# Third expert matrix issued from ScalarE's own DMA queue instead of SyncE's

## The chip, the cores and the metric

One core of one Trainium2 chip. The metric is the device time of one execution in microseconds (us). Engines are named TensorE (PE), VectorE (DVE), ScalarE (ACT), GpSimd (POOL) and SyncE (SP). SP only issues transfers; 16 DMA engines carry them out.

## The reference

A transformer layer over two sequences (4 and 8 tiles of 128 tokens, model width 1024), all in float32: a projection, bidirectional retention beside latent attention, an output projection, and then a mixture of 32 experts of which each token takes two. The change touches only the experts. Tokens are sorted by expert into blocks of at most 128 rows, and each block takes the three matrices of its expert:

```
def expert_block(args):
    xb, e = args
    return (jax.nn.silu(xb @ w_g[e]) * (xb @ w_u[e])) @ w_d[e]

y_pad = lax.map(expert_block, (x_pad.reshape(nb, MOE_BLOCK, D), blk_e)).reshape(P, D)
contrib = (y_pad[dest] * flat_w[order][:, None]).astype(h.dtype)
```

w_g and w_u are 1024 x 512, w_d is 512 x 1024, so each is 2 MB and a block needs 6 MB of weights. Matrices 0, 1 and 2 below are gate (w_g), up (w_u) and down (w_d); the third matrix is down.

## The kernel before

The kernel mixes the tokens first (phases project, latent, mix, up to about 865 us) and then runs the expert blocks (`phase_experts`), one block n after another, n = 0 to 2 * last + 1. Blocks go in pairs: n = 2r + half. The first pair is written out, pairs 1 to last - 1 are a hardware loop with the register r, and the last pair is written out again with final set. Each engine has its own program, and they meet at semaphores.

For each matrix there are two places in SBUF, one for even and one for odd blocks (`ex.raw[half][m]`). A product in full precision is made of three passes (`three_passes`, L96 to L98), so a landed matrix is split: ACT writes the rounded upper part (`ex.upper`, L1871, one place for each m), DVE subtracts it and leaves the remainder where the landed matrix was (`ex.lower`, L1876). So a place is free only when TensorE is through with that block's product.

TensorE, in step n: the gate product of n (sets s_gate), the up product of n (s_up), turning of the next block's rows (L2497), three quarters of the down product of n - 1, turning of the hidden rows of n (`turn_hidden`, L2527, which needs DVE's L2662 of n), the last quarter of the down product of n - 1 (s_y = n).

ACT, in step n: upper part of gate (`split(0)`), upper part of the rows (L2578), upper part of up (`split(1)`), its half of taking out the down product of n - 2 (`take_y`, L2585, waits for s_y at n - 1), then `late` for n - 1: upper part of down and of the hidden rows (L2595); at the end the silu of n (L2615). In the very last block `take_y` stands ahead of `split(1)`. DVE, in step n: remainder of gate, `hidden(n - 1)` (L2662), remainder of the rows (L2648), remainder of up, its half of `take_y` (L2655), then remainder of the hidden rows (L2666) and of down for n - 1.

SP issues all weights of block 2 on, in the order gate(n), up(n), down(n - 1), each after the product that frees its place: s_gate, s_up or s_y at n - 1. GpSimd gathers each block's rows and adds its results to x_mid in HBM by indirect transfers in a queue of its own (L2392, L2401); `take_y` also waits for the earlier of these (s_store) and for the gate column (s_copied). At the end SP fetches x_mid, ACT and DVE normalise it (L2622 to L2700), and SP stores it.

Of the kernel before, what the change touches and what calls it, by code (L numbers as in the profile page):

```python
# [1773 lines left out]
NE, NG, EPG = 32, 4, 8  # L1774
# [48 lines left out]
class Experts:  # L1823
# [39 lines left out]
    def load(self, sp, w_exp, e, m, half):  # L1863

        sp.dma_start(self.raw[half][m][:, 0:4096], w_exp[m][e]).then_inc(self.s_raw[half][m], 16)
# [408 lines left out]
def phase_experts(nc, block, sems, split, plain, acc, ex, w_exp, h_rows, table, s_tick, x_mid, g_final, out, s_normed, count_blocks,  # L2274
# [4 lines left out]
    with ExitStack() as ctx:  # L2279
# [8 lines left out]
        blocks, n_pairs = ex.blocks, ex.n_pairs  # L2288
# [11 lines left out]
        s_gate, s_up, s_y = ex.s_gate, ex.s_up, ex.s_y  # L2300
# [17 lines left out]
        def last_pair(eng):  # L2318
            return eng.value_load(n_pairs[0:1, 1:2], min_val=0, max_val=(MORE + 1) // 2) + (NE // 2 - 1)
# [14 lines left out]
        @block.sync  # L2334
        def _(sp):
            sp.wait_ge(s_normed, TILES)
            sp.dma_start(g_row[:], g_final.partition_broadcast(P)).then_inc(s_const, 16)

            def load(n, half, pieces):
                e = expert(n)  # L2340
                for m in pieces:
                    sp.wait_ge(ex.used(m), n - 1)
                    ex.load(sp, w_exp, e, m, half)

            def expert(n):
                return n if isinstance(n, int) else sp.value_load(blocks[0:1, 0, bass.ds(n, 1)], min_val=0,
                                                                  max_val=NE - 1)

            def step(r, half):
                n = 2 * r + half  # L2350
                load(n, half, (0, 1))
                load(n - 1, 1 - half, (2,))

            load(2, 0, (0, 1))
            step(1, 1)
            sp.wait_ge(ex.s_pairs, 1)
            last = last_pair(sp)
            with sp.Fori(2, last) as r:
                for half in range(2):
                    step(r, half)  # L2360
            for half in range(2):
                step(last, half)
            load(2 * last + 1, 1, (2,))
            for half in range(2):
                sp.wait_ge(s_store[half], 16 * last)

            def fetch(j):
                sp.dma_start(x_place[j // 2][:, span(j)].rearrange("p (t n) -> p t n", t=2),
                             x_mid[2 * j:2 * j + 2].rearrange("t p n -> p t n")).then_inc(s_xmid[j], 16)

            def keep(i):
                sp.wait_ge(s_out, i + 1)
                sp.dma_start(out[order[i]], x_sum[order[i]]).then_inc(s_kept, 16)

            for j in (2, 3, 0, 1):
                fetch(j)
            sp.wait_ge(s_gate, 2 * last + 2)
            for j in (4, 5):
                fetch(j)
            for i in range(TILES):  # L2380
                keep(i)
            sp.wait_ge(s_kept, 16 * TILES)
            sp.wait_ge(s_late_out, 32)
# [187 lines left out]
        def _(act):  # L2571
            def split(j, r, half):
                ex.upper(nc.scalar, j, r, half)
# [6 lines left out]
            def take_y(n, r, half):  # L2580

                act.wait_ge(s_y, n + 1)
                act.wait_ge(s_copied, n + 1)
                act.wait_ge(s_store[half], 16 * r)
                nc.scalar.activation(y_sb[half][:, 0:512], py[:, 0:512], ACT.Copy,  # L2585
                                     scale=gate[half][:, 0:1]).then_inc(s_ya, 1)

            def late(r, half, first):

                n = 2 * r + half  # L2590
                split(2, r, half)
                act.wait_ge(s_ht, n + 1)
                if not first:
                    act.wait_ge(s_y, n)
                nc.scalar.copy(hT_hi[:], ph[:]).then_inc(s_hhi, 1)  # L2595

            def step(r, half, final):
                n = 2 * r + half
                again = not (isinstance(r, int) and n == 0)
                if again:  # L2600
                    split(0, r, half)
                rows_hi(n)
                if final and half:
                    take_y(n - 2, r - 1, half)
                if again:
                    split(1, r, half)
                if isinstance(r, int):
                    if n:
                        late(0, 0, True)
                else:  # L2610
                    if not (final and half):
                        take_y(n - 2, r - 1, half)
                    late(r if half else r - 1, 1 - half, False)
                act.wait_ge(s_gate, n + 1)
                nc.scalar.activation(act_g[:], pg[:], ACT.Silu).then_inc(s_silu, 1)  # L2615

            last = each_block(act, step)
            act.wait_ge(s_eps, 1)
            nc.scalar.activation(root[:, TILES + 2:], eps[:], ACT.Sqrt, bias=eps[:])
# [218 lines left out]
```

## Time and profile before

| | |
|---|---|
| median of 3 runs | 1498.81 us (1496.68 to 1499.14) |
| the profiled execution | 1496.44 us, span 1494.6 us |
| share of the span busy: PE, DVE, ACT, POOL | 93%, 73%, 57%, 26% |
| mean granted clock of TensorE | 0.975 |
| DMA traffic | 329.12 MB, mean 220 GB/s |

The page divides the span into 40 slices; the expert blocks fill the slices from the 24th on. In the rows a line of a timeline is: start in us, duration in us, engine and source line, operation, what it writes and reads, and in brackets the idle time of the engine ahead of it with what ended it. SPq is SP's sequencer issuing a transfer. plain, even_lo, split, odd_rest, odd_gate and shared are the SBUF areas in which the places of the matrices lie.

### The profile page before, as it was taken

To read this page: it belongs to the slowest core of one execution; us is meant where nothing else is said; L and a number is where in the kernel's file an instruction comes from. 1 tells how busy PE (TensorE), PEld (TensorE's weight loads), DVE (VectorE), ACT (ScalarE), POOL (GpSimd) and SP (SyncE) were. 2 spreads that over 40 slices of the span, in tenths; PEclk is the share of its full clock that TensorE was granted. 3 is DMA by queue.
4 is the path that set the end of the run, shared out by engine and by line. 5 is a ranking of instruction groups with operands and counts; after the bars stand their busy time and mean duration, and the time that the engine had idled before them with its cause. 6 is when DMAs were issued, how large, how long until landed. Compare 5 with 4: busy or idle time off the path is not lost.

```text
span 1494.6 us, 23102 instructions
## 1 busy us (share of the span) xinstructions
PE 1394.5 (93%) x8472; PEld 1152.7 (77%) x8472; DVE 1085.8 (73%) x1526; ACT 857.6 (57%) x1028; POOL 390.8 (26%) x282
## 2 busy tenths in 40 slices
PE   5999899999999999998999679999999999999983
PEld 4788788888877788787888568888888877777771
DVE  4766776444558677773666778999998888888876
ACT  5644353334456555553444447777777777777764
POOL 2000111111143000000222234665543333333431
PEclk9999999999999999999999879999999999999996
DMA  8344431222131110114666559999999999999987
GB/s 279 103 159 143 145 106 53 107 81 82 65 95 48 57 58 29 29 57 136 218 246 231 198 176 356 391 388 393 393 393 389 381 369 374 374 379 377 375 283 291
DMA packets 63242, 329.12 MB, mean 220 GB/s; under 512 B 11862, under 2 KB 18406, under 8 KB 50882
## 3 DMA queue, kind: packets, MB, share of 16 engines
q1 hardware_dynamic: 45906, 278.60, 49.0%
q0 software_dynamic: 17264, 49.56, 10.9%
q8 instruction: 45, 0.74, 0.2%
q14 instruction: 27, 0.22, 0.0%
HBM read 285.06 MB, written 51.80 MB: 225 GB/s over the span
## 4 chain that ended last, share of the span: by engine, by line
PE 32%; DMA 13%; issue 3%; DVE 3%; ACT 3%; SPq 0%; POOLq 0%; POOL 0%; DVEq 0%; ACTq 0%
PE acc L96 10%; PE acc L98 9%; PE acc L97 9%; DMA plain<-in_w_gate 8%; DMA odd_gate<-in_w_gate 3%; ACT shared L1871 2%; PE acc L2497 1%; PE acc L2527 1%; PE acc L2075 1%; DMA s_h_rows<-plain 1%; DVE split L1876 1%; PE acc L2086 1%; DVE plain L2662 0%; DVE plain L2700 0%; DMA plain<-s_h_rows,plain 0%
## 5 line engine op out<-in xcount | busy, mean ns | idle before, releaser
L96 PE MATMUL acc<-shared,split 128*128 128x512 f32 x936 | 376.1, 402 | 6.8 <-DVE split L1876 3.5
L98 PE MATMUL acc<-shared,split 128*128 128x512 f32 x936 | 367.6, 393 | 0.0
L1876 DVE TENSOR_TENSOR even_lo<-plain,shared 128x4096 fp32r<-128x4096 f32 x48 | 211.7, 4420 | 7.0 <-ACT shared L1871 5.9
L96 PEld LDWEIGHTS acc<-shared,split 128*128 128x128 f32 x936 | 177.7, 190 | 43.7 <-DVE split L1876 3.7
L96 PE MATMUL pa<-shared,a_xT_hi 128*128 128x512 f32 (+1 forms) x480 | 193.6, 403 | 16.5 <-DVE a_w_lo L737 14.2
L98 PEld LDWEIGHTS acc<-shared,split 128*128 128x128 f32 x936 | 176.9, 189 | 38.2
L1871 ACT CAST shared<-plain 128x4096 fp32r<-128x4096 f32 x48 | 174.3, 3634 | 36.3 <-DMA plain<-in_w_up 13.9
L98 PE MATMUL pa<-shared,a_xT_lo 128*128 128x512 f32 (+1 forms) x480 | 186.9, 389 | 0.0
L97 PE MATMUL acc<-even_lo,split 128*128 128x512 f32 x384 | 150.6, 392 | 0.0
L1876 DVE TENSOR_TENSOR split<-odd_rest,shared 128x4096 fp32r<-128x4096 f32 x31 | 137.1, 4422 | 6.1 <-ACT shared L1871 5.8
L2392 POOL DMA_INDIRECT plain<-s_h_rows,plain x32 | 133.1, 4158 | 21.9 <-issue 12.4
L1871 ACT CAST shared<-odd_rest 128x4096 fp32r<-128x4096 f32 x31 | 112.7, 3634 | 25.9 <-DMA odd_rest<-in_w_up 13.8
L2401 POOL DMA_INDIRECT s_x_mid<-plain x30 | 48.3, 1611 | 280.7 <-DVE plain L2655 279.1
L96 PEld LDWEIGHTS pa<-shared,a_xT_hi 128*128 128x128 f32 x480 | 91.3, 190 | 36.2 <-issue 11.6
L97 PE MATMUL acc<-shared,split 128*128 128x512 f32 x304 | 119.0, 391 | 0.0
L97 PE MATMUL pa<-a_w_lo,a_xT_hi 128*128 128x512 f32 (+1 forms) x288 | 111.2, 386 | 0.0
L98 PEld LDWEIGHTS pa<-shared,a_xT_lo 128*128 128x128 f32 x480 | 91.3, 190 | 17.6
L97 PE MATMUL acc<-split 128*128 128x512 f32 x248 | 97.3, 392 | 0.0
L97 PEld LDWEIGHTS acc<-even_lo,split 128*128 128x128 f32 x384 | 72.9, 190 | 14.3
L1531 ACT CAST c_pT_hi<-pa 128x512 fp32r<-128x512 f32 x80 | 44.7, 589 | 64.4 <-PE pa L1363 61.2
L97 PE MATMUL pa<-shared,a_xT_hi 128*128 128x512 f32 x192 | 75.6, 394 | 0.0
L2425 POOL COPY plain<-plain 128x1 f32<-128x1 f32 x28 | 74.6, 2664 | 0.0
(352 smaller groups left out, 2741.2 us busy)
## 6 DMA issues: line engine op xcount, KB each, us to landing
plain<-in_w_gate SPq DMA_DIRECT2D x16, 2048.0 KB
plain<-in_w_up SPq DMA_DIRECT2D x16, 2048.0 KB
plain<-in_w_down SPq DMA_DIRECT2D x16, 2048.0 KB
odd_rest<-in_w_down SPq DMA_DIRECT2D x16, 2048.0 KB
odd_gate<-in_w_gate SPq DMA_DIRECT2D x16, 2048.0 KB, 19.8
odd_rest<-in_w_up SPq DMA_DIRECT2D x16, 2048.0 KB, 20.7
a_x_turned<-in_x_turned SPq DMA_DIRECT2D x24, 512.0 KB, 3.5
a_x_row<-in_x SPq DMA_DIRECT2D x12, 512.0 KB, 5.0
```

The costliest lines, as they stand in the source:

```text
L96: pe.matmul(out, st_hi, mv_hi, start=first, stop=False)
L97: pe.matmul(out, st_hi, mv_lo, start=False, stop=False)
L98: return pe.matmul(out, st_lo, mv_hi, start=False, stop=last)
L1531: nc.scalar.copy(pT3_hi[:, at:at + 4, j * P:(j + 1) * P], pt[:, c * 512:(c + 1) * 512].rearrange("p (k i) -> p k i", k=4)).then_inc(s_phi, 1)
L1871: eng.copy(self.w_hi[m], self.raw[half][m][:, 0:4096]).then_inc(self.s_whi[m], 1)
L1876: eng.tensor_tensor(self.w_lo[half][m], self.raw[half][m][:, 0:4096], self.w_hi[m].bitcast(F32), ALU.subtract).then_inc(self.s_wlo[m], 1)
L2075: ins = pe.transpose(pt[:, k * P:(k + 1) * P], x2[:, half, k:D:KD], ident[:])
L2086: ins = pe.matmul(pr[some, 0:NG + NE], hT[:, k * P + some.start:k * P + some.stop], w_r[:, k, :], start=k == 0, stop=k == KD - 1, tile_pos ...
L2392: pool.indirect_dma_start(out=xg[half][:], out_offset=None, in_=h_rows, in_offset=bass.IndirectOffsetOnAxis(ap=index, axis=0), bounds_chec ...
L2401: pool.indirect_dma_start(out=x_rows, out_offset=bass.IndirectOffsetOnAxis(ap=index, axis=0), in_=y_sb[half][:], in_offset=None, bounds_ch ...
L2425: nc.gpsimd.tensor_copy(gate[half], lists[:, n, 1:2].bitcast(F32)).then_inc(s_copied, 1)
L2497: ins = pe.transpose(px[:, k * P:(k + 1) * P], xg[half][:, k:D:KD], ident[:])
```

## The change

The loads of the third matrix of blocks 2 on leave SP's program. ACT issues them in its own queue, right behind `take_y`, with the expert's number loaded into a register of its own and the same wait on s_y, which `take_y` has met already. SP issues gate and up alone.

```
-            def load(n, half, pieces):
+            def load(n, half):
                 e = expert(n)
-                for m in pieces:
+                for m in range(2):
                     sp.wait_ge(ex.used(m), n - 1)
                     ex.load(sp, w_exp, e, m, half)
...
             def step(r, half):
                 n = 2 * r + half
-                load(n, half, (0, 1))
-                load(n - 1, 1 - half, (2,))
-
-            load(2, 0, (0, 1))
+                load(n, half)
+
+            load(2, 0)
             step(1, 1)
...
-            load(2 * last + 1, 1, (2,))
...
+            def load_third(n, half):
+
+                e = act.value_load(blocks[0:1, 0, bass.ds(n, 1)], min_val=0, max_val=NE - 1)
+                act.wait_ge(s_y, n - 1)
+                ex.load(act, w_exp, e, 2, half)
...
                 if final and half:
                     take_y(n - 2, r - 1, half)
+                    load_third(n, half)
                 if again:
                     split(1, r, half)
...
                     if not (final and half):
                         take_y(n - 2, r - 1, half)
+                        load_third(n, half)
                     late(r if half else r - 1, 1 - half, False)
```

## Rows read from the trace of the kernel before

**Rows 1.** The page, busy time, share of the span and instructions of each engine.

```profile
PE 1394.5 (93%) x8472; PEld 1152.7 (77%) x8472; DVE 1085.8 (73%) x1526; ACT 857.6 (57%) x1028; POOL 390.8 (26%) x282
```

**Rows 2.** Windows: length, busy us of each engine, granted clock, DMA share, GB/s.

```profile
1060.00:1105.00 45.00, 45.00 (x213) 37.69 (x212) 41.05 (x22) 34.56 (x20) 23.80 (x7) 1.00 1.01 394
...
1195.00:1240.00 45.00, 43.48 (x202) 35.65 (x201) 37.36 (x20) 33.51 (x20) 18.48 (x9) 1.00 0.99 372
```

**Rows 3.** Timeline of SP's issues in the expert blocks.

```profile
905.48 0.33 SPq L1865 DMA_DIRECT2D plain<-in_w_down  x1
...
1070.84 0.33 SPq L1865 DMA_DIRECT2D odd_gate<-in_w_gate  x1
...
1106.35 0.33 SPq L1865 DMA_DIRECT2D odd_gate<-in_w_gate  x1
...
1173.50 0.33 SPq L1865 DMA_DIRECT2D odd_rest<-in_w_down  x1
1178.95 0.33 SPq L1865 DMA_DIRECT2D odd_gate<-in_w_gate  x1
1184.25 0.33 SPq L1865 DMA_DIRECT2D odd_rest<-in_w_up  x1
...
1405.23 0.33 SPq L1865 DMA_DIRECT2D odd_gate<-in_w_gate  x1
...
1437.57 0.33 SPq L1865 DMA_DIRECT2D odd_rest<-in_w_down  x1
```

**Rows 4.** Tile odd_gate, 880 to 920 us.

```profile
DMA to landing us min/median/max: 7.8/7.8/7.8
```

**Rows 5.** Tile odd_gate, 1300 to 1340 us.

```profile
DMA to landing us min/median/max: 21.2/21.2/21.2
```

**Rows 6.** Tile odd_rest, 1300 to 1340 us (the up matrix).

```profile
DMA to landing us min/median/max: 23.0/23.0/23.0
```

**Rows 7.** Chain that ended last: start, us, what.

```profile
1367.49 21.18 DMA odd_gate<-in_w_gate
...
1396.72 0.69 DVE plain L2662
```

**Rows 8.** Timelines of ACT, DVE and PE, 1399 to 1417 us.

```profile
1401.79 3.64 ACT L1871 CAST shared<-plain 128x4096 fp32r<-128x4096 f32 x1 [1.47 <-DMA plain<-in_w_down]
...
1399.08 4.43 DVE L1876 TENSOR_TENSOR split<-odd_rest,shared 128x4096 fp32r<-128x4096 f32 x1 [0.49 <-ACT shared L1871]
...
1405.12 0.39 PE L97 MATMUL acc<-split 128*128 128x512 f32 x1
...
1416.61 0.75 PE L2527 MATMUL acc<-plain 128*128 128x128 f32 x4 [1.11 <-DVE plain L2662]
```

**Rows 9.** DMA queues and issues, 1000 to 1100 us: packets, MB, share; landing last.

```profile
q1 hardware_dynamic: 2357, 34.31, 83.7%
q0 software_dynamic: 1596, 4.59, 17.6%
...
odd_gate<-in_w_gate SPq DMA_DIRECT2D x3, 2048.0 KB, 16.2
...
plain<-s_h_rows,plain POOLq DMA_INDIRECT x6, 14.7
```

**Rows 10.** Timeline of ACT where it enters its loop.

```profile
894.17 3.63 ACT L1871 CAST shared<-plain 128x4096 fp32r<-128x4096 f32 x1 [0.40 <-issue]
```

**Rows 11.** Timeline of SP at the end, four fetches in a row.

```profile
1447.87 2.08 SPq L2368 DMA_DIRECT2D plain<-s_x_mid  x4
```

**Rows 12.** Timeline of POOL, two register loads and a direct load.

```profile
1394.96 0.60 POOL L2408 DMA_DIRECT2D plain<-s_table  x1 [3.18 <-issue]
```

**Rows 13.** Timelines of DVE and PE in a block bound by TensorE.

```profile
937.24 0.68 DVE L2662 TENSOR_TENSOR plain<-plain,acc 128x512 f32<-128x512 f32 x1
...
938.93 0.63 PE L2527 MATMUL acc<-plain 128*128 128x128 f32 x4
```

**Rows 14.** Timeline of ACT in the last block.

```profile
1438.03 3.62 ACT L1871 CAST shared<-odd_rest 128x4096 fp32r<-128x4096 f32 x1
```

## Prediction, made before the changed kernel was run

> **What bounds the kernel now.** I read the page first: TensorE is busy for 93% of the span [rows 1], so a change of a few transfers can only matter where TensorE waits. The windows come next. From about 925 us the kernel is in the expert blocks, and there two things are full at once: at 1060 to 1105 us TensorE is busy for all 45 us and the DMA share is 1.01; at 1195 to 1240 us the DMA share is still 0.99, but TensorE has lost 1.5 of 45 us [rows 2]. So the stretch begins bound by TensorE and ends bound by the DMA engines. SP's issues give the size of it. Two blocks take 1106.35 - 1070.84 = 35.51 us, so one takes 17.75 us; from 1106.35 to 1405.23 us there are 16 blocks in 298.88 us, so one takes 18.68 us [rows 3].
>
> The time from issue to landing shows the same thing as a growing backlog: a gate matrix of an odd block takes 7.8 us at 893 us [rows 4], 16.2 us in the middle [rows 9], and 21.2 us at 1330 us [rows 5], where an up matrix takes 23.0 us [rows 6]. Up to about 1100 us TensorE asks for a block each 17.75 us and the DMA engines need more than that, so each request waits longer. At about 21 us the latency stops growing, because now TensorE waits. The chain of waits says for which load: gate matrix, 21.18 us from issue to landing, then ACT's rounded copy, DVE's remainder, DVE's product L2662, and TensorE's turning of the hidden rows [rows 7]. That last step idles 1.11 us for L2662 at 1416 us [rows 8]. The third matrix is nearly as late: ACT waits 1.47 us for it at 1401.79 us [rows 8]. All three are kept waiting by one queue that is served in order.
>
> **The change, part by part.** (1) *30 waits and issues leave SP*, the first at 905.48, the last at 1437.57 us [rows 3]. SP had waited for the same event that now releases ACT's half of the product (s_y at n - 1), and gate, up and third were already in the order in which their places come free, so nothing in SP's queue was held back by the third one: 0 us.
>
> (2) *ACT gets a register load, one wait that is already met, and one DMA issue, per block.* The trace has no such pair on ACT. Nearest rows: ACT enters its loop with one register load at the cost of 0.40 us of "issue" [rows 10]; SP's four fetches take 2.08 us, so an issue is at most 0.52 us [rows 11]; GpSimd needs 3.18 us ahead of its small direct load, for two register loads, and 0.60 us for the issue [rows 12]. From below it is 0, if ACT's sequencer does it while its half of taking out the product still runs. I take 0.4 + 0.3 = 0.7 us, near ACT's and SP's own rows; GpSimd's 3.8 us is the upper end. What hides it: in the part bound by the DMA, ACT waits 1.47 us for the third matrix at just this place, and that wait goes. In the early part, the 0.7 us pass through ACT's copy of the hidden rows to DVE, whose L2662 ends at 937.92 us while TensorE comes to it at 938.93 us [rows 13]: 1.0 us of slack, so 0.7 us are hidden. With that cover gone, each block would lose what is over 1.0 us. In the last block the issue stands ahead of the copy of the up matrix at 1438.03 us [rows 14], after a wait for TensorE and on the path to the end: **+0.7 us**, once.
>
> (3) *The third matrix no longer queues behind gate and up; it shares the engines with them.* A block needs 18.68 us of the DMA engines, so one matrix with its part of the row traffic counts as s = 6.23 us. If an engine takes the two queues in turn, the third matrix gets half, lands 12.5 us after its issue and not after about 20 as gate does, so it is early by some 8 us that nobody needs. Gate and up pay for it. Call the work in SP's queue W when the third matrix is issued (time 0). Gate is issued at 5.45, up at 10.75 [rows 3]. Up to 12.45 SP's queue works at half rate, then in full to 18.68, then again at half.
> - Gate: W - 2.7 + 6.23 left at 5.45; W left at 12.45; W - 6.23 left at 18.68. It lands at 18.68 + 2 (W - 6.23), a latency of 13.2 + 2 (W - 6.23).
> - Up: lands at 31.13 + (W - 6.23), a latency of 20.4 + (W - 6.23).
>
> The chain allows gate the 21.2 us of now [rows 5], so W = 10.2. Up then takes 24.4 us; it takes 23.0 now, and DVE is through with it at 1403.51 us, where TensorE's first product with it comes at about 1405.0 [rows 8]: 1.5 us of room, so it fits just. At a gate issue the two queues then hold 10.2 - 2.7 + 6.23 = 13.7 and 3.5, together 17.2 us of work, where one queue holds 21.2 us. The DMA engines are full in both kernels, so at any time the same work has been delivered; the kernel that can live with a smaller backlog is further back in its blocks. TensorE would stand **4.0 us** behind at the end of the stretch, and meet its limit two or three blocks earlier than at 1106 us. Ends: 0, if the engines serve the queues by age; 6.2 us, if the third matrix goes first altogether (W = 8.0 by the same working, a backlog of 15.0).
>
> What the rows say of the sharing: a gather of rows in GpSimd's queue lands after 14.7 us, a gate matrix in SP's after 16.2 us, with 17.6% and 83.7% of the engines [rows 9]; so the queues are served beside each other, though this doesn't give their weights. The Trainium skill (DMA: Bandwidth & Descriptors, "Queues, rings and completion order") says that each engine goes round the queues in which it has work, packet by packet. By that rule the term is the one with halves, 4.0 us; by service in order of age it would be 0.
>
> Sum: 4.0 + 0.7 = **+4.7 us**. The profiled execution took 1496.44 us with a span of 1494.6, 2.4 us under the median of the runs, 1498.81; on the median it is 1498.8 + 4.7 = **1503.5 us**. Within 0.2% (3 us) a change can't be told from none.
>
> **Rivals.** *A: hidden anyway.* The third matrix's early landing lets ACT run 0.8 us ahead, DVE begins the remainder of gate sooner, and gate and up have room that I don't see; or the queues are served by age. Then 0 to 2 us, 1499 to 1501 us. For it: how close together the waits for all three matrices are. Against: the chain goes by gate alone [rows 7].
>
> *B: faster.* At 1060 to 1105 us the engines move 394 GB/s, at 1195 to 1240 us 372 GB/s, at a share of 1.01 and 0.99 [rows 2]: as busy, and with 5% less moved. If that is lost where one transfer of SP's queue follows another, a second queue could fill it. All of it back makes every block one of 17.75 us: 16 x 0.93 = 14.9 us less, with 0.7 for the tail 1484.6 us. It decides from a third of it on (4.7 of 14.9 us); half of it gives 1496 us. Against it: the DMA share is full already, so there are no idle engines to give work to. The Trainium skill (same page, "Issuing engines are not separate DMA queues") says that transfers from several issuing engines run on the same 16 DMA engines and that only issue time is saved. By that rule this rival is empty.
>
> *C: ACT becomes the bound.* At 3.8 us for a register load and an issue, 2.8 us pass the slack of 1.0 us in each block: blocks of 20.5 us against 17.75 to 18.68, some 70 us in all, 1570 us. GpSimd's row speaks for it, ACT's and SP's against.
>
> **Chances.** The forecast (3 to 7 us slower) 0.43; A 0.28; B 0.25; C 0.04. Slower by over 0.2%: 0.43 + 0.04 = 0.47. Same: A's 0.28, and I leave it there. Faster: 0.25. Cases of both signs stand in the range: 1489 us is B with about 80% of the lost rate back, 1509 us is the forecast with its upper end of 6.2 us and some 3 us more for an issue that costs a little over 1 us. The forecast's own range is 1501 to 1507.
>
> **What would show it.** Third matrix: landing some 12 us after issue, and ACT's wait for it gone. Gate: latency again about 21 us and ACT waiting for it; up: about 24 us and the largest wait. Blocks of 18.7 us beginning near 1080 us; 370 to 380 GB/s as before. The issue on ACT: 0.3 us, with the copy behind `take_y` starting 0.7 us later against it than before, where neither waits for data. I am wrong if the rate in GB/s moves (B, or its opposite, two streams of large packets that disturb each other), or if the third matrix lands after 20 us (A).

## The result, and the profile after

The changed kernel takes 1505.61 us, median of 7 runs (1502.8 to 1510.02), where the kernel before takes 1498.81 us beside it (7 runs, 1496.68 to 1500.36). The ratio is 1.0051 [1.0036, 1.0066]: it is **slower by 6.8 us**. The forecast was +4.7 us. Direction and size hold, and the change is well under 1% of the time; the place where the time is lost is another one than forecast, as the views below show.

The profiled execution took 1505.95 us with a span of 1503.8 us, 9.2 us more than the one before. Executions of one and the same kernel differ by up to 7 us here, so the medians carry the size and the profile the place. Its lines are renumbered: the turning of the rows is L2495 (it was L2497), the gather L2390 (L2392), the scatter L2399 (L2401), ACT's half of `take_y` L2583 (L2585), DVE's L2661 (L2655), DVE's hidden product L2668 (L2662), the turning of the hidden rows L2525 (L2527).

The page of the changed kernel, the chain that ended last by line:

```profile
DMA plain<-s_h_rows,plain 16%; PE acc L96 7%; PE acc L98 6%; PE acc L97 6%; PE acc L2495 1%; POOL s_x_mid L2399 1%; DVE split L1876 1%; DVE even_lo L1876 1%; ACT shared L1871 1%; POOL plain L2423 1%; PE acc L2075 1%; DMA s_h_rows<-plain 1%;
```

The busy times are those of [rows 1] within 5 us. New is the head of the chain: 16% of the span is transfers from s_h_rows, the gathers of a block's rows in GpSimd's queue. It was a gate matrix in [rows 7]. The list of DMA issues of the page (KB each, median us to landing) says why no matrix stands there:

```profile
plain<-in_w_gate SPq DMA_DIRECT2D x16, 2048.0 KB, 14.8
plain<-in_w_up SPq DMA_DIRECT2D x16, 2048.0 KB, 18.3
...
plain<-in_w_down ACTq DMA_DIRECT2D x15, 2048.0 KB, 15.2
```

A gate matrix lands after 14.8 us and up after 18.3 us, against 21.2 and 23.0 us in [rows 5, 6]. These two have room now, and ACT waits for neither. What has none stands in the waits of the changed kernel, 880 to 1450 us (us in total, times, longest):

```profile
ACT shared L1871 <- issue: 17.6, 31, 0.7
PE acc L2495 <- DMA plain<-s_h_rows,plain: 17.0, 16, 3.8
```

TensorE waits 16 times, 17.0 us, for gathered rows; the wait for the hidden product is down to one, of 2.9 us. In the kernel before it was the reverse: its waits at the same place, 900 to 1450 us, are

```profile
PE acc L2527 <- DVE plain L2662: 10.4, 16, 1.1
```

with no wait for rows at all. ACT has no wait for a weight matrix left; its idle time ahead of the upper parts is 31 times "issue", its own new issues. The DMA view of 1120 to 1340 us (queues, q1 being SP's, q0 GpSimd's, q10 the new one of ACT: packets, MB, share of 16 engines; then issues: median us to landing) of the changed kernel:

```profile
q1 hardware_dynamic: 3396, 49.45, 54.4%
q10 hardware_dynamic: 1689, 24.63, 28.8%
q0 software_dynamic: 3405, 9.02, 16.5%
...
s_x_mid<-plain POOLq DMA_INDIRECT x12, 16.4
plain<-s_h_rows,plain POOLq DMA_INDIRECT x11, 23.9
```

and the same view of the kernel before:

```profile
q1 hardware_dynamic: 5084, 74.03, 84.8%
q0 software_dynamic: 3350, 8.97, 15.6%
...
s_x_mid<-plain POOLq DMA_INDIRECT x12, 13.2
plain<-s_h_rows,plain POOLq DMA_INDIRECT x12, 16.9
```

The traffic is the same, 83.1 against 83.0 MB. A gather takes 7.0 us longer, a scatter 3.2 us longer. How that reaches TensorE is seen in the chain of the changed kernel (start, us, what):

```profile
1155.42 1.16 PE acc L2495 x8
...
1165.16 0.75 DVE plain L2661
...
1166.90 1.61 POOL s_x_mid L2399
1168.87 24.23 DMA plain<-s_h_rows,plain
1193.14 1.16 PE acc L2495 x8
```

Taking out a product (L2661) releases the scatter; GpSimd issues the gather behind it, in the same queue; TensorE turns the rows the moment they land, 24 us later. This closed loop takes 37.7 us for two blocks (1193.14 - 1155.42), of which 13.5 us lie between the turning and the gather's issue (1168.87 - 1155.42). At the pace of the early blocks, 35.5 us for two, that leaves 22.0 us for a gather; one that lands after 16.9 us has 5 us to spare, one of 24 us sets the pace.

How much room the loop leaves isn't fixed, though, for a small copy of GpSimd's (L2423) stands between scatter and gather. It takes 0.78 us in most blocks from 1019 us on, but 4.4 to 5.0 us in those from 929 to 1001 us. It is slow where VectorE has begun its work on the hidden rows (L2672, with the remainder L1876 right behind it) before the copy begins. Then the copy ends when that remainder does (987.25 and 987.22 us below); where the copy begins first, as at 1130.54 us with L2672 at 1130.72 us, it is short. GpSimd, VectorE and TensorE of the changed kernel where it stalls for the first time:

```profile
982.45 4.80 POOL L2423 COPY plain<-plain 128x1 f32<-128x1 f32 x1
987.41 5.08 POOL L2390 DMA_INDIRECT plain<-s_h_rows,plain  x1 [0.16 <-issue]
...
982.80 4.42 DVE L1876 TENSOR_TENSOR split<-odd_rest,shared 128x4096 fp32r<-128x4096 f32 x1
...
987.75 1.16 PE L2495 MATMUL acc<-plain 128*128 128x128 f32 x8 [0.23 <-DMA plain<-s_h_rows,plain]
```

In such a block the gather is issued 17.8 us after the turning (987.41 - 969.61), so 17.7 us are left for it. The gather of 969.48 us lands after 18.2 us, and TensorE waits for it. The kernel before has the same slow copy up to 1106 us; there the gather is issued 17.1 us after the turning, TensorE turns the rows 18.4 us after that without a wait, and they land after 14.7 us. Later its copy takes 0.77 us, TensorE comes to the rows 22 us after the issue, and they land after 16.9 us. So what the third queue uses up is a reserve of 3.7 us early and of 5 us later.

SP's gate issues give the size, block by block:

```profile
875.45 0.33 SPq L1865 DMA_DIRECT2D plain<-in_w_gate  x1
...
982.24 0.34 SPq L1865 DMA_DIRECT2D plain<-in_w_gate  x1
...
1337.18 0.33 SPq L1865 DMA_DIRECT2D odd_gate<-in_w_gate  x1
1360.57 0.34 SPq L1865 DMA_DIRECT2D plain<-in_w_gate  x1
...
1413.83 0.33 SPq L1865 DMA_DIRECT2D odd_gate<-in_w_gate  x1
```

The 29 blocks are 6 of 17.80 us on the mean (to 982.24), 19 of 18.68 us (to 1337.18), one of 23.39 us, and 3 of 17.75 us: 538.4 us. In the kernel before they are 13 of 17.77 us and, by [rows 3], 16 of 18.68 us: 529.9 us. The slow blocks are as long as before. The 8.5 us come from stalling at 982 us where it was 1106 us (three more slow blocks, 3 x 0.91 = 2.7 us), and from the block of 23.39 us, which is 5.6 us longer than a free one; 0.2 us is left. That block is one event of this loop: TensorE waits 3.78 us for a gather that was issued behind a table load in the same queue and took 25.70 us, and runs at a lower clock after the wait:

```profile
1346.23 1.28 PE L2495 MATMUL acc<-plain 128*128 128x128 f32 x8 [3.78 <-DMA plain<-s_h_rows,plain]
...
1346.00:1351.00 5.00, 4.77 (x18) 4.03 (x19) 2.21 (x4) 4.02 (x3) 1.25 (x1) 0.66 1.01 379
```

The second line is a window, with columns as in [rows 2]. The granted clock is 0.66 there, against 1.00 before the wait: for most of these 5 us TensorE runs at the lower of its two levels (1.2 and not 2.4 GHz), with products 0.43 us apart that are 0.23 us apart otherwise. By 5.0 x 0.34 this costs some 1.7 us, an estimate, so the event is 3.8 us of waiting and most of the rest is clock. In e12 below a block of 20.47 us stands at the same place. After it the last three blocks run at full pace. Windows (columns as in [rows 2]) of the changed kernel:

```profile
925.00:1100.00 175.00, 170.70 (x798) 140.99 (x797) 154.88 (x77) 129.51 (x76) 89.34 (x30) 1.00 1.00 383
1120.00:1340.00 220.00, 211.88 (x987) 174.26 (x986) 189.80 (x96) 159.74 (x94) 92.57 (x36) 1.00 1.00 378
```

and of the kernel before:

```profile
925.00:1100.00 175.00, 175.00 (x831) 146.76 (x830) 159.88 (x81) 132.62 (x79) 105.95 (x30) 1.00 1.01 390
1120.00:1340.00 220.00, 213.41 (x992) 174.85 (x990) 190.63 (x93) 160.43 (x95) 83.35 (x37) 1.00 1.00 377
```

TensorE loses 4.3 us in the first window, where it lost nothing before; in the second both kernels are bound by the DMA engines and move the same 377 or 378 GB/s. The clock is 1.00 in all four, so apart from the one event above the difference isn't one of clock.

Last, the new issue on ACT, in the block at 958 us:

```profile
958.90 0.69 ACT L2583 ACTIVATE plain<-acc,plain 128x512 f32<-128x512 f32 x1 [1.81 <-PE acc L98]
959.67 0.34 ACTq L1865 DMA_DIRECT2D odd_rest<-in_w_down  x1
960.11 3.64 ACT L1871 CAST shared<-plain 128x4096 fp32r<-128x4096 f32 x1 [0.52 <-issue]
```

The issue itself takes 0.34 us and ACT is idle for 0.52 us; the copy starts 1.21 us after `take_y`, where it was 0.59 us before: 0.62 us more.

### The profile page after: what moved, and what is told of

Its sections match the earlier page's. It is cut to its first block, busy times and chain, and to the rows that moved or that the text cites. A ratio compares the mean times of both kernels' runs of the same rounds, so it can differ in the third digit from the quotient of the medians.

```text
span 1503.8 us, 23112 instructions
## 1 busy us (share of the span) xinstructions
PE 1397.4 (93%) x8472; PEld 1153.9 (77%) x8472; DVE 1083.5 (72%) x1526; ACT 857.5 (57%) x1029; POOL 386.1 (26%) x282
## 4 chain that ended last, share of the span: by engine, by line
PE 23%; DMA 17%; issue 5%; DVE 4%; POOL 2%; ACT 1%; POOLq 0%; SPq 0%; ACTq 0%; DVEq 0%
DMA plain<-s_h_rows,plain 16%; PE acc L96 7%; PE acc L98 6%; PE acc L97 6%; PE acc L2495 1%; POOL s_x_mid L2399 1%; DVE split L1876 1%; DVE even_lo L1876 1%; ACT shared L1871 1%; POOL plain L2423 1%; PE acc L2075 1%; DMA s_h_rows<-plain 1%; PE acc L2086 1%; PE acc L2525 1%; DVE plain L2661 0%
## 5 line engine op out<-in xcount | busy, mean ns | idle before, releaser
L1876 DVE TENSOR_TENSOR even_lo<-plain,shared 128x4096 fp32r<-128x4096 f32 x48 | 211.0, 4418 | 10.4 <-ACT shared L1871 10.2
L96 PE MATMUL pa<-shared,a_xT_hi 128*128 128x512 f32 (+1 forms) x480 | 194.4, 405 | 14.8 <-DVE a_w_lo L737 12.5
L1876 DVE TENSOR_TENSOR split<-odd_rest,shared 128x4096 fp32r<-128x4096 f32 x31 | 136.9, 4417 | 7.2 <-ACT shared L1871 7.0
L2390 POOL DMA_INDIRECT plain<-s_h_rows,plain x32 | 136.3, 4258 | 22.4 <-issue 12.8
L2399 POOL DMA_INDIRECT s_x_mid<-plain x30 | 48.3, 1612 | 293.8 <-DVE plain L2661 292.3
L98 PEld LDWEIGHTS pa<-shared,a_xT_lo 128*128 128x128 f32 x480 | 91.8, 191 | 17.7
L2576 ACT CAST split<-acc 128x512 fp32r<-128x512 f32 x64 | 34.6, 590 | 83.5 <-PE acc L2495 83.5
## 6 DMA issues: line engine op xcount, KB each, us to landing
plain<-in_w_gate SPq DMA_DIRECT2D x16, 2048.0 KB, 14.8
plain<-in_w_up SPq DMA_DIRECT2D x16, 2048.0 KB, 18.3
odd_gate<-in_w_gate SPq DMA_DIRECT2D x16, 2048.0 KB, 14.7
odd_rest<-in_w_up SPq DMA_DIRECT2D x16, 2048.0 KB, 18.5
plain<-in_w_down ACTq DMA_DIRECT2D x15, 2048.0 KB, 15.2
```

Source lines behind the costliest of these rows:

```text
L96: pe.matmul(out, st_hi, mv_hi, start=first, stop=False)
L98: return pe.matmul(out, st_lo, mv_hi, start=False, stop=last)
L1876: eng.tensor_tensor(self.w_lo[half][m], self.raw[half][m][:, 0:4096], self.w_hi[m].bitcast(F32), ALU.subtract).then_inc(self.s_wlo[m], 1)
L2390: pool.indirect_dma_start(out=xg[half][:], out_offset=None, in_=h_rows, in_offset=bass.IndirectOffsetOnAxis(ap=index, axis=0), bounds_chec ...
L2399: pool.indirect_dma_start(out=x_rows, out_offset=bass.IndirectOffsetOnAxis(ap=index, axis=0), in_=y_sb[half][:], in_offset=None, bounds_ch ...
L2576: nc.scalar.copy(xT_hi[:, b * 512:(b + 1) * 512], px[:, b * 512:(b + 1) * 512]).then_inc(s_xhi, 1)
```

## The experiments

Theory G after the first look: the third queue delays GpSimd's packets, gathers come late, and that is the loss. Rivals: ACT's issue costs the time (I); the smaller backlog that gate and up can bear costs it, as the prediction had it (W); the time is bound to come back wherever a gap is closed, since another part of the same starved queues is late next (L).

### What ACT's issue costs

**e1**: the kernel before, and ACT gets the register load, the waits and a transfer of 64 bytes at the place of the new issue. The weights stay with SP.

```
+            def idle_issue(n):
+                e = act.value_load(blocks[0:1, 0, bass.ds(n, 1)], min_val=0, max_val=NE - 1)
+                act.wait_ge(s_y, n - 1)
+                act.wait_ge(s_dummy, 16 * (n - 2))
+                act.dma_start(dummy[bass.ds(e, 1), :], ident_row).then_inc(s_dummy, 16)
...
                         take_y(n - 2, r - 1, half)
+                        idle_issue(n)
```

> The kernel before (SP issues all three matrices), with ACT made to load the expert's register and to issue a transfer of 64 bytes (HBM to HBM, nobody reads it) at the place where the changed kernel issues the third matrix. So it has ACT's work without the second stream of large packets. Theory G (the changed kernel loses its time because the row gathers get a smaller share of the DMA engines): gathers land after 14 to 17 us as before, no waits of TensorE for them, and the time is 0 to +1 us against before. Rival (ACT's issue is the cost): +4 us or more, with L2662 late by what ACT loses. Rival of the prediction (gate and up delayed): 0 to +1 us too.

Measured: 1501.91 us, 1.0028 [1.0015, 1.0041], +4.2 us. Its issue is dearer than the one it stands for (0.54 us of ACT's sequencer and 0.8 to 0.9 us of idle ACT, against 0.34 and 0.52), and it shows: early blocks take 17.93 us, not 17.77. The copy behind it starts 0.88 us later against `take_y` than before. That is less than the 1.0 us of slack that the prediction read in [rows 13], and it is not hidden, so the slack is smaller than that. Of the loss 2.1 us stand in the blocks and 1.7 us in the tail of the profiled execution. Gathers land after 14.8 us and scatters after 13.0, and no wait for rows appears.

**e7**: the same, leaner, with a fixed destination and one wait less.

```
-                act.wait_ge(s_y, n - 1)
-                act.wait_ge(s_dummy, 16 * (n - 2))
-                act.dma_start(dummy[bass.ds(e, 1), :], ident_row).then_inc(s_dummy, 16)
+                act.wait_ge(s_dummy, 16 * (n - 2))
+                act.dma_start(dummy[0:1, :], w_exp[2][e][0:1, 0:16]).then_inc(s_dummy, 16)
```

> As the first run with ACT's work alone, but with the same number of waits and a fixed destination (64 bytes of the expert's third matrix, read by nobody), since that run's work took ACT 0.8 to 0.9 us in each block against 0.5 to 0.6 in the changed kernel. If what was over the 1.0 us of slack cost it 2 us in the early blocks, this one takes them in 17.75 us, and is +0.5 to +2 us against before. If ACT's issue costs the kernel 4 us by another way, it stays at +4.

Measured: 1501.84 us, 1.0021 [1.0011, 1.0032], +3.0 us, with 0.75 us of idle ACT per issue, a copy that starts 0.85 us later, and early blocks of 17.89 us. It was expected at 0.5 to 2 us, with blocks of 17.75 us. Both dummies cost ACT more than the real issue does, so their 3 to 4 us are no price for it. A direct test was needed.

**e12**: the changed kernel, with the load put behind `late`'s copy of the hidden rows instead of ahead of the copy of down. ACT's sequencer then does it while a copy of 3.6 us still runs.

```
                         take_y(n - 2, r - 1, half)
-                        load_third(n, half)
                     late(r if half else r - 1, 1 - half, False)
+                    if not (final and half):
+                        load_third(n, half)
```

> The changed kernel with the third matrix issued by ACT behind the copy of the hidden rows, 4.7 us later, where ACT waits for TensorE anyway, in all but the last block. If ACT's issue time is part of the loss, this takes it away, and if the third matrix is early by 5 us, nothing is lost by the delay: the time falls by 1 to 3 us against the changed kernel. Theory G (the share of GpSimd's queue) expects gathers to stay near 24 us and waits near 17 us, so no more than 2 us of change, as the same bytes share the engines, only later.

Measured: 1504.44 us, 1.0044 [1.0032, 1.0056], +6.7 us on its own chip. Timeline of ACT in e12, then its waits, 880 to 1450 us:

```profile
1069.10 3.63 ACT L1871 CAST shared<-plain 128x4096 fp32r<-128x4096 f32 x1
1069.43 0.34 ACTq L1865 DMA_DIRECT2D odd_rest<-in_w_down  x1
```

```profile
PE acc L2495 <- DMA plain<-s_h_rows,plain: 18.6, 20, 2.5
```

The issue at 1069.43 us lies under the copy of down; ACT's idle time from issues falls to 0.9 us in all. It comes 0.92 us after `take_y` and not some 5 us, as was expected: ACT's sequencer reaches it while the copy still runs. The loss stays, +6.7 of +6.8 us, and TensorE still waits 18.6 us for rows.

One number seems to speak against G: gathers land after 20.3 us, not near 24. But they are issued later against their scatter, since GpSimd's copy takes the long time in every block of e12 (start, us):

```profile
1167.16 4.55 POOL L2423 COPY plain<-plain 128x1 f32<-128x1 f32 x1
1171.88 5.08 POOL L2390 DMA_INDIRECT plain<-s_h_rows,plain  x1 [0.16 <-issue]
```

From the scatter's issue (1166.13 us) to the gather's landing (1192.26 us) it is 26.1 us in e12 and 26.2 us in the changed kernel (1166.90 to 1193.10), where the kernel before has some 19. This sum is what the third queue lengthens, whenever the gather is issued. For I the medians alone don't decide: the intervals of e12 and of the changed kernel leave room for 2 or 3 us. The profiles say more. The early blocks of the changed kernel are as short as before, but ACT's issue isn't without effect in them: it stands in the chain at 977 us, ahead of the first stall, as it begins VectorE's remainder later and with it ends GpSimd's slow copy later. The gather is issued 17.8 us after the turning, where it is 17.1 us in the kernel before and in e12. With these 0.7 us of room given back, e12 stalls at 999 us and not at 982. That is one slow block, 0.9 us; with the 0.6 us of the tail it makes some 1.5 us for I, an estimate. The rest of the loss is there without ACT's issue time.

### Giving the gathers room

**e2**: the changed kernel, with the gather for block n + 3 issued ahead of the scatter of n - 1, in the loop (blocks 3 to 29). Nothing but GpSimd's order changes.

```
-                pool.wait_ge(s_xt, 2 * n + 2)
-                settle_waits(pool, s_tick)
-                gather_rows(half, lists[:, n + 2, 0:1])
+                if n < NE - 5:
+                    pool.wait_ge(s_xt, 2 * n + 4)
+                    settle_waits(pool, s_tick)
+                    gather_rows(1 - half, lists[:, n + 3, 0:1])
```

> The changed kernel with each row gather of blocks 3 to 29 issued ahead of the scatter of the block before, some 11 us sooner; nothing else changes. Theory G: TensorE's waits for gathered rows (17 us in all) go, although gathers still take 20 to 25 us to land; the blocks of 18.7 us begin later, and the time falls by 4 us or more against the changed kernel, to about that of before (1496 to 1502 us). The prediction's own step (gate and up bind through their shared queue at a backlog of 17 us): waits for gathers go, waits of ACT for gate and up come in their place, and the time stays near 1503 us. Rival (ACT's issue or a lower DMA rate): no change against the changed kernel.

Measured: 1508.17 us, 1.0067 [1.0051, 1.0083], +10.5 us. The waits for rows are gone but for one of 7.3 us in block 30, which this edit leaves in the old order, and the stall begins at 1073 us, not 982. The profiled stretch from the first to the last gate issue is 530.1 us, that of the kernel before 529.9 and of the changed kernel 538.4. So the late rows are what lengthened the stretch. But from the last gate issue to the end it is 98.0 us, where it was 89.4, and the time rises, against the 4 us or more that G expected it to fall.

**e3**: the same edit in the kernel before.

> The kernel before with the same earlier gathers. Theory G: gathers were never waited for there, so 0 within 2 us; the weights' queue stays the limit (gate 21 us from issue to landing). If it is faster by over 3 us, GpSimd's order cost time before too, by a way that no row shows.

Measured: 1499.12 us, 1.0011 [1.0001, 1.002]. Where the rows weren't late, having them earlier is worth nothing. So the order by itself gains nothing and costs at most 0.2%.

**e5**: e2 with the last blocks treated the same way, so that all gathers of blocks 3 to 31 go early; GpSimd's last steps are written out.

```
-                pool.wait_ge(s_xt, 2 * n + 2)
+                pool.wait_ge(s_xt, 2 * n + 4)
                 settle_waits(pool, s_tick)
-                gather_rows(half, lists[:, n + 2, 0:1])
+                gather_rows(1 - half, lists[:, n + 3, 0:1] if n < NE - 5 else late[0][:, 0:1])
```

> The changed kernel with all gathers of blocks 3 to 31 ahead of the scatter of the block before; the run before with earlier gathers left out the last two, and its last issue of a gate matrix came 530.1 us after the first (538.4 in the changed kernel, 529.9 in the kernel before), but it then waited 7.3 us for the rows of block 30. (GpSimd's loop for the last blocks is written out for the 32 blocks of this input.) Theory G (the changed kernel's loss in the stretch of blocks is the wait for gathered rows, and nothing else): no wait for rows, the time 1497 to 1502 us, 4 us or more under the changed kernel, and over before by no more than the 0.7 us of the tail and a little for gate and up. Rival (what the earlier gathers gave is always lost again, because the DMA work is the same and the backlog decides): it stays at 1503 to 1508 us, with the wait at another place.

Measured: 1505.3 us, 1.0044 [1.0028, 1.006], +6.5 us. Waits of e5, 880 to 1450 us:

```profile
POOL s_x_mid L2399 <- DMA s_x_mid<-plain: 199.3, 18, 14.9
...
ACT shared L1871 <- DMA odd_rest<-in_w_up: 32.4, 10, 3.5
```

and its median landings, 1120 to 1340 us:

```profile
plain<-in_w_gate SPq DMA_DIRECT2D x6, 2048.0 KB, 18.7
plain<-in_w_up SPq DMA_DIRECT2D x6, 2048.0 KB, 23.4
```

TensorE has one wait for rows left, of 1.7 us, and now the picture of the prediction's third step appears: the stall begins at 1071 us (forecast: near 1080), and the largest wait for a matrix is the one for up. Its stretch is 530.7 us, within 1 us of the kernel before. The loss stands in the tail: 95.75 us from the last gate issue to the end, 6.4 more than before. Its chain there (start, us, what):

```profile
1402.64 14.61 DMA plain<-s_table
...
1420.62 15.57 DMA s_x_mid<-plain
```

The chain of the last blocks goes through the scatters. GpSimd starts one only when the one before has landed (199.3 us of waits), a scatter takes 17.8 us where it took 13.2, and a block has 18.6: the scatters are a chain of their own that is nearly as long as the blocks and ends late. The first line above is the experiment's own doing, though. Its edit has GpSimd wait 14.9 us for a table load between two scatters, which then start 22.9 us apart (1397.74 and 1420.62), where the two before them are 19.1 us apart. So up to some 4 of the 6.4 us may be the edit and not the scatters. G had expected the time to fall by 4 us or more; it didn't. That the third queue's delay of the gathers lengthens the stretch is confirmed twice, by e2 and e5. L, that the time is bound to come back, is supported and not shown: in e2, without that wait, GpSimd waits 13.6 us for a scatter ahead of its issues at 1395 us, and the rows of block 30 come 7.3 us late.

**e6**: the kernel before, with DVE's hidden product ahead of the remainder of gate, to see whether the backlog it could bear is worth time.

```
                 if again:
-                    split(0, r, half)
                     hidden(n - 1)
+                    split(0, r, half)
```

> The kernel before with DVE's L2662 (hidden) ahead of the remainder of gate in each block, so that a late gate matrix no longer holds up TensorE's turning of the hidden rows. If the backlog that the blocks tolerate decides the time, as the conservation argument of the prediction has it, gate is allowed some 3 to 5 us more, gate takes 24 to 26 us from issue to landing at the end, and the time falls by 3 to 5 us against before. If DMA work alone decides, 0.

Measured: 1500.41 us, 1.0008 [0.9994, 1.0022]: no difference. The expectation missed. Gate now lands after 22 us (21.2 before) and up after 23.4: 0.8 us more backlog for gate, where 3 to 5 were expected. It is not a clean test either: with the new order the first block takes 20.13 us and not 17.80, so 2.3 us are lost before the DMA engines are full, and whatever the order gains behind it is hidden by that.

**e8**: e5 and e6 together.

> The two edits together on the changed kernel: all gathers early, and L2662 ahead of the remainder of gate. If the third matrix in its own queue costs what the prediction's step says (gate and up pay for a third matrix that nobody needs so early), this stays some 3 to 5 us over the kernel before with L2662 first. If the separate queue is harmless once the gathers have their slack, the two are equal within 2 us.

Measured: 1514.83 us, 1.0116 [1.0093, 1.0138]. Worse by 9.5 us than e5, with gate landing after 18.5 us and up after 23.3, much as in e5. Its first block takes 20.29 us, as in e6. Its profiled execution took 1504.96 us, 10 us under its median, so the profile doesn't show where the median's time goes; this stays open.

### Is it the size of the packets?

In the DMA views above, one packet takes share x 220 us x 16 engines / packets: q10 0.60 us for 14.6 KB, q1 0.56 us, q0 0.17 us for 2.6 KB. The idea: if an engine serves the queues by turns, a small packet of GpSimd waits for one large packet of each other queue. Then smaller packets in the third queue should relieve the gathers. The edit of **e9** and **e11** cuts each row of the third matrix (16 KB) into runs of 4 KB, in two transfers; e9 does it to the changed kernel, e11 to the kernel before, as its control; **e10** is e9 with e5's order of gathers.

```
+        place = self.raw[half][m][:, 0:4096].rearrange("p (a b n) -> p a b n", a=2, b=2)
+        matrix = w_exp[m][e].rearrange("p (a b n) -> p a b n", a=2, b=2)
+        for i in range(2):
+            sp.dma_start(place[:, :, i, :], matrix[:, :, i, :]).then_inc(self.s_raw[half][m], 16)
```

**e4** came first: the same cut in four transfers on ACT.

```
+        for i in range(4):
+            cols = slice(1024 * i, 1024 * (i + 1))
+            sp.dma_start(self.raw[half][2][:, cols], w_exp[2][e][:, cols]).then_inc(self.s_raw[half][2], 16)
```

> The changed kernel with the third matrix loaded in four parts, so that its rows are 4 KB long and not 16 KB, four issues on ACT in place of one. If the engines take the queues in turn by packet, the gathers (4 KB packets) lose less to it: they land after 15 to 19 us and not 24, the third matrix lands later (over 18 us), and TensorE's waits for gathers fall below 5 us; ACT pays about 1.1 us more in each block. If the queues share by bytes or time, the gathers stay at 24 us and the waits at 17 us.

Measured: 1541.33 us, 1.0294 [1.0278, 1.031]. Four issues leave ACT idle for up to 3.3 us in a block, and ACT is the bound from the first block on (19.8 us each). Gathers land after 16.3 us, without a wait for rows, but at 358 GB/s the engines have less to do, so this proves nothing.

> The changed kernel with the third matrix in rows of 4 KB and not 16 KB, by two transfers (pieces 0 and 2, then 1 and 3) and not four, so that ACT pays for one issue more and not three. If the engines take the queues in turn by packet, a round of the three queues is 16 + 4 + 4 KB and not 16 + 16 + 4, so GpSimd's transfers get their turn sooner: gathers under 20 us and not 24, TensorE's waits for rows under 5 us and not 17, and the time between before and the changed kernel, if ACT's second issue (0.35 us) stays under the slack of its path. If the share goes by bytes or time, gathers stay at 24 us and the time is that of the changed kernel or more.

> All gathers early (as in the run before with that edit, which took 1505.3 us: the blocks were on time, but GpSimd's scatters landed after 17.7 us and their chain set the end) and the third matrix in rows of 4 KB. If the starved queue of GpSimd is the whole loss, scatters land in 13 to 16 us, GpSimd waits less for them, and the time is 1498 to 1503 us. If the separate queue costs what the prediction said (backlog of gate and up), it stays at 1504 or more with ACT waiting for the up matrix.

> The control for the two runs with short rows: the kernel before with the third matrix in rows of 4 KB, all in SP's queue. Shorter packets may lower the rate of the engines. By the packets' own durations (16 KB in 611 ns, 4 KB in 159 ns, 4% less per byte for a third of the weights) I expect +0 to +8 us; what it costs is to be taken off the two others. Gathers should land in under 14.7 us.

Measured: e9 1522.51 us, 1.0153 [1.0131, 1.0175]; e10 1526.55 us, 1.0174 [1.0154, 1.0194]; e11 1518.23 us, 1.0133 [1.0118, 1.0149]. What e9 and e10 expected of the landings holds (gathers under 20 us, scatters 13 to 16 us), what they expected of the time does not. The control missed its expectation of 0 to 8 us: runs of 4 KB in a third of the weights cost 20 us in the kernel before, whose engines are still full but move 363 GB/s instead of 377. The DMA view of e9, 1120 to 1340 us:

```profile
q10 hardware_dynamic: 6523, 25.16, 30.3%
...
plain<-s_h_rows,plain POOLq DMA_INDIRECT x12, 17.1
```

and of e11:

```profile
plain<-s_h_rows,plain POOLq DMA_INDIRECT x11, 15.5
```

With packets of 4 KB (0.16 us by the working above) the third queue, at as large a share as before (30.3% against 28.8%), adds 1.6 us to a gather and 0.7 us to a scatter (13.4 against 12.7), where large packets add 7.0 and 3.2 us. In both pairs the gather stands 1.98 us behind its scatter in nearly every block, so the landings compare. That the delay depends on how the third matrix is cut is shown. That turns of one packet each are the reason is not, for the packets of short stretches show another sharing. First the changed kernel from 1168 to 1172 us, 4.5 to 8.5 us after ACT's issue of 1163.46 us; then from 1178 to 1182 us, when that load is through; last e9, 1162 to 1165 us, 3.7 to 6.7 us after its issue of 1158.30 us (packets, MB, share):

```profile
q10 hardware_dynamic: 71, 1.06, 62.6%
q1 hardware_dynamic: 26, 0.38, 22.0%
q0 software_dynamic: 36, 0.11, 15.7%
...
q1 hardware_dynamic: 87, 1.31, 77.2%
q0 software_dynamic: 82, 0.25, 23.3%
...
q10 hardware_dynamic: 312, 1.21, 99.8%
```

Nearly alone, SP's and GpSimd's queues get about one packet each, 87 to 82. With ACT's load among them they still do roughly, 26 to 36, but ACT's queue gets 71, two to three times as many. In e9 it has the engines to itself for 3 us, 312 packets to none. So GpSimd is slowed not by one large packet more in each turn, but because it gets few turns or none while ACT's load runs: that takes from 2 to 14 us after the issue with large packets, and from 2 to 8 us with small ones. The Trainium skill (DMA: Bandwidth & Descriptors, "Queues, rings and completion order") says that an engine goes round its queues and drains a whole packet, of several descriptors, from one before it takes the next. If the profile's packets are such descriptors, uneven counts like these don't contradict it, but no run here shows where such turns begin and end. Why ACT's queue gets so much stays open.

There is a second limit to these runs: TensorE waits for no rows in e9, but ACT idles up to 2.5 us a block for two such issues (53.5 us in all) and is part of the bound, so the engines are a little less loaded. Against its control e9 is 4.3 us slower and e10 8.3 us slower; how much of this is ACT's two issues and how much the queue isn't separated. e10 has gathers of 12.4 us and scatters of 13.5 us, and single blocks of up to 24.4 us whose cause wasn't looked for.

## Why the prediction came out as it did

**What bounds the kernel now**: held. In the later stretch the rate is the same in both kernels (378 and 377 GB/s), and so is the length of a slow block (18.68 us).

**(1) SP, 0 us**: held. Nothing in the trace shows SP's queue gaining or losing by it.

**(2) ACT's issue, 0.7 us, hidden in the blocks**: held in size, and nearly in its cover. 0.62 us more between `take_y` and the copy; the first six blocks take 17.80 us on the mean, as long as before within 0.02 us; the tail is longer by as much, from last gate issue to the end 90.0 us against 89.4 us, though one execution each can't prove 0.6 us. The cover was read too large: e1 and e7 start the copy 0.85 to 0.88 us later and already lengthen each early block by 0.1 to 0.2 us, so it ends somewhere above 0.62 us and below 0.85 us, not at 1.0 us. And the issue takes 0.7 us of room from the early gathers (e12), a path that the step didn't look at.

**(3) The sharing, 4.0 us**: this is the step that failed. Its frame stands: the DMA engines are full in both kernels, the changed kernel lives with a smaller backlog (a gate matrix lands after 14.8 us, not 21.2), meets its limit earlier and is further back. Its sentence "the chain allows gate the 21.2 us of now, so W = 10.2" is wrong. Gate and up never became the limit. The working shared the engines between two queues and spread the row traffic over the matrices as a part of s, as if it had no deadline; but there were three queues, and the gather is the transfer with the least room. [Rows 9] showed it landing after 14.7 us, where TensorE turned the rows 18.4 us after its issue: 3.7 us of room, while gate had 5 us of room to grow from 16.2 to 21.2 us. With the third queue a gather took 18.2 us at 969 us, with latencies still growing, and TensorE reached the limit at 982 us, five blocks before the forecast's 1080. The step's signs in the trace missed with it: gate lands after 14.8 us and not 21, up after 18.3 us and not 24, and ACT waits for neither. Gate and up can be tested alone in e5, where the gathers have room: with up at its limit of 23.4 us (the step said 24.4), the step's own working gives W = 9.2 and a gate latency of 19.2 us; measured 18.7 and 19.0. The arithmetic of halves is near; the sharing itself isn't one of halves. The third matrix takes 15.2 us and not 12.5, in the changed kernel and in e5. Its queue has 62.6% of the engines for the 4 us shown above, and then a long tail: 17% from 12 to 14 us after the issue. What makes that tail is open.

And the 4.0 us themselves? In e5 the stretch is only 0.8 us longer than before, though the stall begins two blocks earlier than 1106: its 18 blocks after 1071 us take 335 us, 18.6 each, where the kernel before has 18.68. What a smaller backlog costs by itself is thus below what single executions can tell, and not shown to be 4.0.

**Rivals.** A's time, 0 to 2 us, fell, and service by age with it, as the third matrix lands after 15.2 us and not 20; its other half, that gate and up have room, did not fall, since neither is waited for. B (a second queue fills lost rate) fell: 378 GB/s against 377 at a DMA share of 1.00; that transfers issued by different engines run on the same 16 DMA engines (the Trainium skill, DMA: Bandwidth & Descriptors, "Issuing engines are not separate DMA queues") agrees with this; it also says that only issue time is saved, and here none was, but 6.8 us were lost. C (ACT becomes the bound) isn't there with one issue at 0.52 us; it is with four (e4). The prediction's remark that two streams of large packets might disturb each other pointed the right way without meeting it: the rate didn't move, and what they crowd out is the third stream, of small ones.

So the forecast's +4.7 us came near the measured +6.8 us partly by luck: the loss is one of the kind expected, a lesser tolerated backlog, set by a queue that the sum left out. **Open**: whether some arrangement would recover it. Gathers early doesn't (e2, e5). In e5 the scatters are next on the chain, with a wait of the experiment's own among them; the same order without that wait, and scatters that needn't be serial, weren't tried. No kernel run here beats the kernel before; e6, the nearest, is 0.08% slower, which is no difference.

## What to carry to other kernels

With the DMA engines full, the further queue added no bandwidth here; it redistributed it, and the queue with the smallest packets lost. Before a transfer is moved to a queue of its own, list for every other queue the time from issue to use and the time from issue to landing: the smallest difference is what the change spends, and it needn't belong to the transfers that the change is about. Read that room at several places, and from issue to use: GpSimd's copy of 0.8 or 4.5 us moved it by 3.7 us within one run. If a wait that you remove comes back under another name at the same total (e2, e5), suspect that the resource is bound and not the order, and first look whether your edit brought the new wait with it.

## What was not expected of the hardware

- One more queue of 2 MB transfers, at equal traffic (83.1 against 83.0 MB in 220 us), lengthened the indirect gathers of 4 KB rows from 16.9 to 23.9 us and the scatters from 13.2 to 16.4 us.
- The queues didn't share evenly: in 4 us of the changed kernel 71 packets of ACT's load went by beside 26 of SP's loads and 36 of GpSimd's, and in 3 us of e9 312 of ACT's beside none.
- A copy of 128x1 by GpSimd took 0.78 us where it began 0.2 us before VectorE's subtraction (L2672, 1130.72 us), and 4.80 us where it began 0.25 us after it (982.20 us): then it ended with the 128x4096 remainder (L1876, 4.42 us) that followed. The gather behind it was issued 3.7 to 4.2 us later.
- Loading a third of the weights in runs of 4 KB instead of 16 KB, in twice as many transfers, cost 20 us of 1498 (363 GB/s against 377, engines full in both).
- A load of 2 MB issued by ACT costs 0.34 us of its sequencer and 0.52 us of idle ACT with the register load, and hardly anything when a copy of 3.6 us is running (0.9 us of idle ACT in all of e12). Two strided issues cost up to 2.5 us a block, four up to 3.3 us.
